# Respaced mixing steps and transfers in a fused decoder layer, with three row scalings on ScalarE

**Profile.** How to read it: one execution, slowest core, us unless ns; L and a number is a source line. 1 busy time by engine, 2 the same in 40 slices (tenths; PEclk the granted TensorE clock), 3 DMA queues, 4 the chain that set the end, 5 groups by cost and what they waited for, 6 DMA issues and landing times.

```text
span 1305.3 us, 24179 instructions; the slowest of 8 cores (1290.5 to 1305.3 us)
## 1 busy us (share of the span) xinstructions
PE 1243.4 (95%) x8221; PEld 711.5 (55%) x8221; DVE 711.7 (55%) x1327; ACT 339.8 (26%) x707; POOL 291.8 (22%) x433
## 2 busy tenths in 40 slices
PE   3899999999999999999999999999999999999997
PEld 2554555654555456546655646556545556565663
DVE  3432346556666556667666334556666764743444
ACT  2121130232333224323333101303323332310112
POOL 2111112222332213223333101113323311311102
PEclk9989999999999999999999999999999998999999
DMA  7897996992354356325548757948853571574652
GB/s 177 161 150 175 182 185 124 190 204 37 53 86 83 54 108 107 65 40 98 89 134 205 181 82 108 163 69 157 161 83 47 95 146 50 123 186 74 112 88 97
DMA packets 50206, 154.28 MB, mean 118 GB/s; under 512 B 6088, under 2 KB 9032, under 8 KB 49800
## 3 DMA queue, kind: packets, MB, share of 16 engines
q0 software_dynamic: 35136, 109.59, 50.7%
q1 hardware_dynamic: 14952, 43.15, 10.2%
HBM read 228.14 MB, written 24.65 MB: 194 GB/s over the span
## 4 chain that ended last, share of the span: by engine, by line
PE 84%; DMA 7%; DVE 4%; issue 3%; ACT 1%; DVEq 0%; POOL 0%; SPq 0%; ACTq 0%; POOLq 0%
PE ps L376 43%; PE ps L395 24%; PE ps L418 7%; PE ps L562 4%; DMA gus<-wgu 4%; PE ps L363 1%; DMA gus<-keep 1%; PE ps L470 1%; DMA xres<-xin 1%; PE ps L552 1%; ACT junk L643 1%; PE ps L412 1%; DMA keep<-gus 1%; DVE th L886 1%; DVE ropeAR L939 1%
## 5 line engine op out<-in xcount | busy, mean ns | idle before, releaser
L376 PE MATMUL ps<-hT,gus 128*128 128x384 bf16 (+1 forms) x4224 | 685.2, 321 | 25.8 <-DMA gus<-wgu 11.4
L376 PEld LDWEIGHTS ps<-hT,gus 128*128 128x128 bf16 x4224 | 411.8, 99 | 277.9 <-issue 49.3
L395 PE MATMUL ps<-wds,hid 128*128 128x512 bf16 (+1 forms) x1540 | 345.7, 379 | 0.0
L674 ACT ACTIVATE th<-ps 128x384 f32<-128x384 f32 (+1 forms) x264 | 125.0, 473 | 600.8 <-PE ps L376 595.1
L886 DVE SCALAR_TENSOR_TENSOR th<-th,ps 128x384 f32<-128x384 f32 (+1 forms) x264 | 140.0, 530 | 253.4 <-ACT th L674 253.2
L395 PEld LDWEIGHTS ps<-wds,hid 128*128 128x128 bf16 (+1 forms) x1540 | 148.8, 99 | 170.9 <-issue 4.2
L904 DVE SCALAR_TENSOR_TENSOR xres<-ps,xres 128x512 f32<-128x512 f32 x140 | 96.6, 690 | 157.6 <-PE ps L395 157.5
L890 DVE TENSOR_TENSOR hid<-ps,th 128x384 bf16<-128x384 f32 (+1 forms) x264 | 141.4, 536 | 44.3 <-PE ps L376 30.4
L1209 POOL TENSOR_TENSOR stat<-stat,mhalf 128x1 f32<-128x1 f32 x121 | 81.7, 676 | 356.8 <-DVE stat L842 356.4
L1198 POOL DMA_DIRECT2D gus<-wgu x110 | 61.9, 563 | 402.5 <-PE ps L376 370.4
L418 PE MATMUL ps<-wreg,hTm 128*128 128x512 bf16 (+1 forms) x552 | 115.0, 351 | 3.1 <-DVE ropeAR L945 3.0
(11 more groups left out here) (103 smaller groups left out, 603.1 us busy)
## 6 DMA issues: line engine op xcount, KB each, us to landing
gus<-wgu POOLq DMA_DIRECT2D x110, 512.0 KB, 6.7
wds<-wd POOLq DMA_DIRECT2D x72, 384.0 KB, 7.2
keep<-gus SPq DMA_DIRECT2D x22, 512.0 KB, 7.1
gus<-keep POOLq DMA_DIRECT2D x22, 512.0 KB, 4.6
xres<-xin SPq DMA_DIRECT2D x18, 512.0 KB, 10.9
yout<-xres SPq DMA_DIRECT2D x17, 512.0 KB, 3.4
wds<-wd POOLq DMA_DIRECT2D x24, 256.0 KB, 6.3
wreg<-win POOLq DMA_DIRECT2D x8, 448.0 KB, 11.7
```

Source lines behind the costliest of these rows:

```text
L376: i = e.matmul(ps[:, b, 0:w], lhsT=gus[q % 3][:, half + kc * 128: half + (kc + 1) * 128], rhs=hT[:, kc, st:st + w], start=(kc == 0), stop= ...
L395: i = e.matmul(ps[0:cols, b, :], lhsT=hid[:, c, j * P:j * P + cols], rhs=wds[m][:, c, :], start=(c == 0), stop=(c == HC - 1))
L674: e.activation(out=th[n % 2][:, 0:w], in_=ps[:, RING_NO["g", n] % 3, 0:w], func=AF.Tanh, scale=0.5).then_inc(S["a_th"], 1)
```

**Old kernel.**

| | before |
|---|---|
| median of 3 runs | 1310.85 us |
| lowest, highest | 1306.54, 1494.56 us |
| profiled execution, its own time | 1306.84 us |
| its span, slowest core (spans of the 8 cores) | 1305.3 us (1290.5 to 1305.3) |
| TensorE matmul busy | 1243.4 us, 95% |
| VectorE busy | 711.7 us, 55% |
| ScalarE busy | 339.8 us, 26% |
| GpSimd busy | 291.8 us, 22% |
| mean granted TensorE clock of that core | 0.988 |
| weight load 512 KB, issue to landing | 6.7 us |
| projection weight load 448 KB, issue to landing | 11.7 us |

**Computes.**

```python
def _rmsnorm(x, g):
    y = xf * lax.rsqrt(jnp.mean(xf * xf, axis=-1, keepdims=True) + EPS)
    return (y * g).astype(x.dtype)

def _ffn_half(x, g, wg, wu, wd):
    h = _rmsnorm(x, g)
    return x + 0.5 * ((jax.nn.silu(h @ wg) * (h @ wu)) @ wd)

hp = _ffn_half(hp, norm_ffn1, ffn1_gate, ffn1_up, ffn1_down)
q, k, v, u, gv = _in_proj(_rmsnorm(hp, norm_mix), w_in, gmlp_v_norm)   # u: gelu, gv: rmsnorm(gelu)
q, k = _rope(q, pos), _rope(k, pos)
ya = _swa_prompt(q, k, v, attn_sinks)          # window 128, sinks, 8 heads on 2 kv heads
yg = u * (tril(ws) @ gv + b_s)                 # chunks of 128
hp = hp + concat(_rmsnorm(ya, g_a), _rmsnorm(yg, g_g)) @ w_out
hp = _ffn_half(hp, norm_ffn2, ffn2_gate, ffn2_up, ffn2_down)
y = _rmsnorm(hp, norm_final)
# d_model 1024, d_ff 2816, 4 x 4096 prompt tokens, 128 x 4 sample tokens; sample tokens attend to a cached window
```

**Change tried.** The steps of the mixing stage move to other units (most of them one later), the first group of tiles starts 6 units later, `vaug` gets a third buffer, and the sample attention is cut in two parts each. The scaling of the mixing stage's input row (`xsm`) and of both halves of its output row (`yan`, `ygn`) is done by ScalarE (activation, Identity, with a scale per row) in place of VectorE. At the start the masks and gains are loaded from ScalarE's queue in place of the input's, an activation on a small tile is put ahead of the first sum, the second and third unit change places, and tiles 3 to 5 are prepared ahead of unit 2 in place of unit 1. The first down weights, the caches, the projection weights and the second group's input are loaded at other units.

```diff
 KEPT_IN = (3, 5)
-SETUP_KV = 16
-FIRST_WIN = 30
+SETUP_KV = 30
+FIRST_WIN = 50
+MIX_DELAY = (6, 0, 0)
 WD_PART = ((0, 3), (3, 6), (6, 9), (9, 11))
 
...
         first.append(len(units))
         for h in range(2):
-            for c in range(h * HC, (h + 1) * HC):
-                for si in range(2):
-                    units.append(("gu", s, c, si))
+            order = [(c, si) for c in range(h * HC, (h + 1) * HC) for si in range(2)]
+            if s == 0 and h == 0:
+                order[1], order[2] = order[2], order[1]
+            for c, si in order:
+                gu[s, c, si] = len(gu)
+                units.append(("gu", s, c, si))
             if h == 1:
                 d1.append(len(units))
             for m in range(2):
                 for j in slot_tiles(s):
                     dn[s, h, j, m] = len(dn)
...
+
 def base(gt):
-    return FIRST[MIX_SLOT[gt // GT]] + MIX_STEP * (gt % GT)
+    return FIRST[MIX_SLOT[gt // GT]] + MIX_DELAY[gt // GT] + MIX_STEP * (gt % GT)
 
 
 def stages(u):
 
-    return [(gt, u - base(gt)) for gt in range(NTILES) if -2 <= u - base(gt) <= 17]
+    return [(gt, u - base(gt)) for gt in range(NTILES) if -2 <= u - base(gt) <= 20]
 
 
...
                 at[s, j] = D1[s - 1] + (0, 2, 4, 6, 8, 9)[i]
+            elif s == 2:
+                at[s, j] = D1[s - 1] + (0, 2, 4, 7, 10)[i]
             elif s > 0:
                 at[s, j] = D1[s - 1] + (i * 2 * len(slot_tiles(s - 1))) // len(tiles)
...
 
-    at = {u: (0, 0, k // 4, k % 4) for k, u in enumerate((3, 5, 7, 9, 11, 13, 15, 17))}
+    at = {u: (0, 0, k // 4, k % 4) for k, u in enumerate((5, 8, 11, 14, 16, 18, 19, 21))}
     phases = [(s, h) for s in range(len(SLOTS)) for h in range(2)]
...
 def late(gt):
-    return 1 if gt == LAST else 0
+    return 3 if gt == LAST else 0
 
...
+                if gt > 0:
+                    u_proj(gt)
             elif gt == 0:
                 return
             elif st == 2:
                 q_proj(gt)
-            elif st == 4:
-                u_proj(gt)
             elif st == 6:
                 gv_proj(gt)
-            elif st == 14 + late(gt):
+            elif st == 15 + late(gt):
                 c_transpose(gt)
-            elif st == 15 + late(gt):
+            elif st == 16 + late(gt):
                 out_proj(gt)
             elif gt == LAST:
-                if st == 10:
-                    sample_scores(gt)
+                if st in (10, 11):
+                    sample_scores(gt, st - 10)
                 elif st == 12:
-                    sample_attend(gt)
                     gmlp(gt)
-                elif st == 13:
+                elif st in (13, 14):
+                    sample_attend(gt, st - 13)
+                elif st == 15:
                     sample_transpose(gt)
-            elif st in (8, 9):
-                scores(gt, st - 8)
-            elif st == 11:
+            elif st in (9, 10):
+                scores(gt, st - 9)
+            elif st == 12:
                 attend(gt)
-            elif st == 12:
                 gmlp(gt)
...
-        e.wait_ge(S["v_ident"], 1)
+        e.wait_ge(S["d_c0"], 32)
         for j in range(3):
             norm_transpose(0, j)
         for u in range(NU):
-            if u == 1:
+            if u == 2:
                 for j in range(3, GT):
                     norm_transpose(0, j)
...
+            e.wait_ge(S["p_rx"], gt + 1)
+            if gt >= 1:
+                e.wait_ge(S["pe_ntm"], gt)
+            e.activation(out=xsm[:, :], in_=xres[:, gt % NX, :], func=AF.Identity,
+                         scale=stat[:, gt % 2:gt % 2 + 1]).then_inc(S["a_xsm"], 1)
+
+        def y_scale(gt):
+            if gt >= 2:
+                e.wait_ge(S["pe_cT"], gt - 1)
+            e.wait_ge(S["p_rya"], gt)
+            e.activation(out=yan[:, :], in_=ya[:, :], func=AF.Identity, scale=stat[:, 3:4]).then_inc(S["a_yan"], 1)
+            e.wait_ge(S["p_ryg"], gt)
+            e.activation(out=ygn[:, :], in_=yg[:, :], func=AF.Identity, scale=stat[:, 4:5]).then_inc(S["a_ygn"], 1)
...
             e.activation(out=ya[0:65, :], in_=ps[0:65, 4, :], func=AF.Copy).then_inc(S["a_soT"], 1)
 
         def mix_early(gt, st):
 
+            if st == 13 and gt > 0:
+                yg_sum(gt)
             if st == -2:
                 mix_sum(gt)
+            elif st == 0:
+                mix_scale(gt)
             elif gt == 0:
                 return
-            elif st == 5:
+            elif st == 14 + late(gt):
+                y_scale(gt)
+            elif st == 6:
                 u_tanh(gt)
             elif st == 7:
                 gv_tanh(gt)
             elif st == 8:
                 gv_sum(gt)
-            elif st == 12 + 2 * late(gt):
+            elif st == 13 + late(gt):
                 ya_sum(gt)
-            elif st == 13:
-                yg_sum(gt)
 
...
+                if gt > 0:
+                    u_square(gt)
             elif gt == 0:
                 return
-            elif st == 4:
-                u_square(gt)
             elif st == 6:
                 gv_square(gt)
             elif gt == LAST:
-                if st == 10:
+                if st == 11:
                     sample_exps(gt)
-                elif st == 12:
+                elif st == 14:
                     sample_evac(gt)
-            elif st in (8, 9):
-                exps(gt, st - 8)
+            elif st in (9, 10):
+                exps(gt, st - 9)
...
+        e.dma_start(out=masks[:, :, :], in_=masks_d.rearrange("p (m q) -> p m q", m=5)).then_inc(S["d_c0"], 16)
+        e.dma_start(out=gfm[:, :, :], in_=gfm_d.rearrange("p (g k) -> p g k", g=4)).then_inc(S["d_c0"], 16)
+        e.wait_ge(S["v_half"], 1)
+        e.activation(out=stat[:, 31:32], in_=mhalf[:, :], func=AF.Square)
         for j in range(GT):
             prep_sum(0, j)
...
-        def mix_scale(gt):
-            e.wait_ge(S["p_rx"], gt + 1)
-            if gt >= 1:
-                e.wait_ge(S["pe_ntm"], gt)
-            e.tensor_scalar(out=xsm[:, :], in0=xres[:, gt % NX, :], scalar1=stat[:, gt % 2:gt % 2 + 1], scalar2=None,
-                            op0=ALU.mult).then_inc(S["v_xsm"], 1)
 
...
 
             if st == -1:
                 mix_mean(gt)
-            elif st == 0:
-                mix_scale(gt)
             elif gt == 0:
                 return
-            elif st == 5:
+            elif st == 6:
                 u_inner(gt)
-            elif st == 6:
-                u_out(gt)
             elif st == 7:
                 gv_inner(gt)
+                u_out(gt)
             elif st == 8:
                 gv_out(gt)
             elif st == 9:
                 gv_mean(gt)
             elif st == 10:
                 gv_norm(gt)
-            elif st == 11 and gt == LAST:
+            elif st == 12 and gt == LAST:
                 sample_masks(gt)
             elif st == 13 + late(gt):
                 y_means(gt)
-            elif st == 14 + late(gt):
-                y_scale(gt)
 
         def mix_after(gt, st):
 
+            if st == 12 and gt > 0:
+                yg_make(gt)
             if st == 1:
                 mix_gain(gt)
             elif st == 3:
                 rotary(gt)
             elif gt == 0:
                 return
-            elif st == 11 + 2 * late(gt):
+            elif st == 12 + late(gt):
                 attn_out(gt)
-            elif st == 12:
-                yg_make(gt)
-            elif st == 14 + late(gt):
+            elif st == 15 + late(gt):
                 c_gain(gt)
-            elif st == 15 + late(gt):
+            elif st == 16 + late(gt):
                 mix_residual(gt)
...
-        e.wait_ge(S["d_c0"], 32)
-        e.memset(mhalf[:, :], -0.5).then_inc(S["v_ident"], 1)
+        e.memset(mhalf[:, :], -0.5).then_inc(S["v_half"], 1)
         prep_mean(0, 0)
         prep_mean(0, 1)
         prep_scale(0, 0)
         prep_mean(0, 2)
         prep_scale(0, 1)
+        e.wait_ge(S["d_c0"], 32)
         prep_gain(0, 0)
         prep_scale(0, 2)
         prep_gain(0, 1)
@@ -1152,7 +1165,7 @@
                 prep_scale(0, 3)
                 prep_mean(0, 5)
                 prep_scale(0, 4)
-            if u == 1:
+            if u == 2:
                 prep_gain(0, 3)
                 prep_scale(0, 5)
                 prep_gain(0, 4)
...
         load_gu(0)
-        for j in range(3):
-            prep_rsqrt(0, j)
+        prep_rsqrt(0, 0)
         load_gu(1)
+        prep_rsqrt(0, 1)
+        prep_rsqrt(0, 2)
         for j in range(3, GT):
             prep_rsqrt(0, j)
         load_gu(2)
...
             for gt, st in stages(u):
-                if st in (8, 9) and 0 < gt < LAST:
-                    mask(gt, st - 8)
-            if FIRST_WIN <= u < FIRST_WIN + 32 and (u - FIRST_WIN) % 4 == 0:
-                load_w_in((u - FIRST_WIN) // 4)
-            if FIRST[1] <= u < FIRST[1] + 16 and (u - FIRST[1]) % 2 == 0:
-                load_w_out((u - FIRST[1]) // 2)
+                if st in (9, 10) and 0 < gt < LAST:
```

(96 more changed lines are left out.)

8 lines of the change are left out of this document (4 added, 4 removed).

**After the run.** Run time stayed within half a per cent, down by 0.38%.

The changed kernel takes 1302.48 us (median of 6 runs, 1300.44 to 1304.15); the kernel before, 1308.35 us beside it. The ratio is 0.9962, 95% interval 0.9951 to 0.9973: faster by 0.4%, about 5 us, where 24 were forecast. The ratio leaves out the one execution of the kernel before that took 1494.56 us, a slow one.

What follows compares the result with a forecast made beforehand. TensorE was taken to bound every stage, busy 1243.4 of 1305.3 us. Start 4.5, weights 7, mixing 8 and clock 2 to 4 us were summed to 22 to 24 us, giving 1287 us, range 1271 to 1306.

Steps and rivals of the forecast that it cites:

- within 2%: Whole kernel: a time within 2% of the kernel before, chance 0.60; faster by over 2% had 0.36, slower 0.04.
- The weight waits lose 7 of 11.4 us: TensorE's waits for gate/up weights, 11.4 us: down weights and caches move later, out of the busiest stretch, winning 7 us.
- The start gives 4.5 us: First transposes and input tiles: 3.5 us won at the later stops and 1 us at the first, 4.5 together.
- The clock gives 2 to 4 us: TensorE's lower clock around gaps in the early stretches: 2 to 4 us won back.
- Mixing gives 8 us: Mixing-stage waits for scaled row (4.7), rotary (3.0) and gate step (2.7), 10.4 us: later stages and ScalarE's passes win 8.
- The rival, a slower kernel at 1340 us: ScalarE holds tanh for GpSimd's power, 1.3 us on 17 tiles; projection weights 11.7 us late; slower by over 2%: 0.04.

**Why the prediction was wrong.**

The forecast was 1287 us, 1.8% faster, from four terms: start 4.5 us, weights 7, mixing 8, clock 2 to 4. The kernel took 1302.48 us, ratio 0.9962 (0.9951 to 0.9973). The direction and "within 2%" held, and the time lies inside the range (1271 to 1306); the size did not. The terms as stated add up to 21.5 to 23.5 us and not to the 22 to 24 of the forecast, which changes nothing here.

**The main cause.** The first mixing group starts 6 units later, and this delay takes back what the moved transfers give. With the new mixing steps, start and scalings, but transfers and first mixing unit as before, the kernel is 0.4% faster (ratio 0.9960) and waits 1.9 us for transfers between 225 and 300 us. With the 6 units of delay added the gain is gone (1.0004) and the wait is 6.7 us. The moved transfers with that delay, on the old steps, give nothing either (0.9999, 6.2 us). If the parts add up, the delay costs 0.44% (1.0004 less 0.9960), the moved transfers alone are worth 0.45%, and what is left is the 0.4% of the steps, as measured. That split is worked out and not measured, and its first number compares two chips. The moved transfers without the delay were not tried: the first projection would then stand at the very unit at which the last of its weights is issued.

**"The weight waits lose 7 of 11.4 us" was the step that failed.** They lost nothing: 11.7 us stand on the slowest core of the changed kernel, in three stops in place of six. Waits were removed where they stood and not asked where they would go. From 36 to 100 us the waits for transfers fell from 5.4 to 0.0 us (mean of the cores), and the cores were 7.2 us ahead at 95 us. Then the caches were in flight with the last down weights (2.0 us of waits near 105 us), the scratch store came out among gate/up loads (4.1 for 2.2 us between 135 and 165), and the delayed mixing left the second slot to begin with bare gate/up units with no mixing work between them (6.3 for 2.2 between 225 and 300). Over 36 to 300 us the sum rose from 11.2 to 12.6 us. The load on the queues is part of it: with most of the projection weights and of the scratch store not moved, the last two stretches wait 1.1 and 2.4 us and the kernel gains another 0.6% (0.9883 beside 0.9947). The pace of use is the other part: the block on which TensorE stood longest landed as late before the change (16.1 us after its issue, 14.8 after the change), only TensorE came to it later then and stood 2.04 us and not 4.52. And it is a matter of bursts, not of the total alone: the DMA share was 0.34 from 120 to 135 us, between two bursts at about 1.0.

**"The start gives 4.5 us" failed too.** It gave none: the waits up to 36 us are 21.1 us before and 21.6 after. The two later stops are a chain (a tile's gain on VectorE, the last tile's scaling, its transpose, its gain) that TensorE waits out a unit later just as before, 1.78 and 1.76 us. The first gate/up matmul hangs on the third input tile, whose sum starts at 14.29 us before and 14.39 after. I had written that the input lands no sooner, and still took 1 us.

**"The clock gives 2 to 4 us" had the wrong sign.** The mean granted clock of the cores went from 0.992 to 0.990 in the profiled executions, about 2 us in 1300; where both kernels were run side by side again, the means over the executions were 0.9920 and 0.9915. The loss lies where the weight waits are: between 60 and 330 us a core spent 4.7 us at the lower level (0.50, 1.2 GHz) before and 10.2 us after, over the whole span 24.0 and 28.4 (means of the 8 cores). The stretch around the stop of 4.52 us that ends at 272.47 us shows it, the 16 matmuls behind the stop taking 5.24 us, where 16 at full clock take 2.76 (length, busy of TensorE, its weight loads, VectorE, ScalarE and GpSimd, clock, DMA share, GB/s):

```profile
270.80:277.50 6.70, 5.03 (x16) 2.34 (x17) 0.56 (x1) 0.49 (x1) 1.06 (x2) 0.50 1.00 156
```

**"Mixing gives 8 us" was right in kind and about half right in size.** The waits for the scaled row and for rotary went, but those on the gate step (VectorE's product that frees a PSUM bank) grew from 2.8 to 7.6 us (mean of the cores), since VectorE now stands 1.03 us per tile for ScalarE's sum ahead of it. All of TensorE's waits for VectorE behind 36 us went from 12.3 to 8.7 us, 3.6 less. They also became fewer, 24.9 and 13.6 per core, and the listed waits understate a stop: one counts only from the modelled end of the last matmul, 321 ns after its start, where in a full stretch the next starts after 162 ns (685.2 us for 4224). By these numbers that is another 1.8 us, an estimate. With the two means moved behind the gate step the waits on it are 1.5 us and the ratio is 0.9922, 3 to 5 us better than the 0.9947 and 0.9962 of the change: these were the missing microseconds of this term.

**The rival, a slower kernel at 1340 us,** had ScalarE holding its tanh for GpSimd's power and the projection weights a transfer late. Neither happened: ScalarE waited 1.5 us in all for the power ahead of the attention half, and no core lists a wait on the projection weights. With the scalings back on VectorE the ratio is 0.9981 (0.9964 to 0.9997), no better than with them on ScalarE, so that move costs nothing. ScalarE takes longer for the same scaling, 737 for 477 ns per 512 columns and 1132 for 746 ns per 1024, 1.5 times, and TensorE lists no wait on it. By the Trainium skill, "Trainium Architecture — The Big Picture", section "The five engines, in one table", VectorE is up to about 3 times faster per element at simple arithmetic. The trace agrees in direction, with 1.5 times.

**What to carry to other kernels.**

Where the queues are full for a long stretch, a transfer moved out of one wait can make the next: write down for every stretch behind it what else is in flight and how fast weights are used up there, and sum the waits to the end of the full stretch. Work that needs no streamed weights is what lets the queues catch up, so delaying it is a cost like a transfer. In an in-order program put a small step that waits for another engine behind the step that releases a buffer: here that one place was worth 0.25 to 0.4%, where all the rest of the change gave 0.4 to 0.5%.

**What the runs showed of the hardware.**

- Stops of nearly the same sum went with more time at the lower clock where they were fewer and longer. Between 36 and 300 us the waits for transfers were 11.2 us in 7.2 stops per core before and 12.6 us in 5.5 stops after, and the time at the lower clock level between 60 and 330 us was 4.7 and 10.2 us. With the old transfers and the delay it was 15.2 us in 7.1 stops, and 8.1 us at the lower level. This is read side by side in kernels that differ in other things too; no run changes the length of the stops alone.
- A transfer's time to landing follows what else is in flight, and not its size alone. The same 512 KB weight block took 11.3 us (median) beside the projection loads and 8.6 us without them, between 225 and 300 us. The 1544 KB scratch store took 6.4 us before and 14.3 us after, at another place of the work, and a quarter of it (386 KB), sent at that same later place, took 9.0 us.
